# A hybrid mixer and MoE layer: the residual held in PSUM, small expert tiles moved, eleven weight buffers instead of ten

**Profile.** One profiled execution on the slowest core, in us unless ns is written; L12 is line 12 of the kernel. 1 busy time (PEld: TensorE's weight loads), 2 busy tenths in 40 slices (PEclk: granted clock), 3 DMA queues, 4 the chain that ended last, 5 costly groups with the idle time before them and its releaser, 6 DMA issues.

```text
span 1230.5 us, 14432 instructions
## 1 busy us (share of the span) xinstructions
PE 1194.2 (97%) x6200; PEld 601.8 (49%) x6200; DVE 331.8 (27%) x649; ACT 297.6 (24%) x486; POOL 155.3 (13%) x60
## 2 busy tenths in 40 slices
PE   8999999999999999999999999999999999999995
PEld 8989888787333333433333333343333333333332
DVE  4737932353111112211211111211121111111113
ACT  5856544433111111111111111111111111111112
POOL 3563366762000000000000000000000000000000
PEclk9999999999999999999999999999999999999998
DMA  9965345679899999999999999999999999999993
GB/s 275 323 183 170 111 142 200 239 266 370 353 431 426 427 429 427 428 427 427 428 426 429 427 428 427 427 427 428 428 427 429 426 428 428 428 428 426 428 428 156
DMA packets 65379, 454.10 MB, mean 369 GB/s; under 512 B 6528, under 2 KB 27136, under 8 KB 40736
## 3 DMA queue, kind: packets, MB, share of 16 engines
q1 hardware_dynamic: 65312, 453.14, 90.2%
HBM read 452.07 MB, written 1.05 MB: 368 GB/s over the span
## 4 chain that ended last, share of the span: by engine, by line
PE 73%; DMA 19%; DVE 3%; ACT 2%; SPq 1%; POOL 1%; issue 1%; DVEq 0%; ACTq 0%
PE ps L839 27%; DMA buffer<-in_w_gate_up 18%; PE ps L892 16%; PE ps L660 10%; PE ps L637 6%; PE ps L786 3%; PE ps L804 2%; PE ps L806 2%; PE ps L833 2%; PE ps L877 1%; ACT area_b L1097 1%; PE ps L798 1%; DMA ring<-in_w_in 1%; DVE w_lo L1138 1%; POOL w_lo L547 1%
## 5 line engine op out<-in xcount | busy, mean ns | idle before, releaser
L839 PE MATMUL ps<-buffer,area_b 128*64 128x512 f32 x2048 | 463.1, 598 | 14.3 <-DMA buffer<-in_w_gate_up 14.3
L839 PEld LDWEIGHTS ps<-buffer,area_b 128*64 128x64 f32 x2048 | 140.7, 137 | 304.7 <-issue 272.0
L892 PE MATMUL ps<-buffer,area_b 128*64 128x512 f32 x1024 | 228.5, 599 | 3.7
L547 POOL TENSOR_TENSOR w_lo<-ring,w_hi 128x1024 fp32r<-128x1024 f32 x44 | 140.2, 3187 | 132.8 <-ACT w_hi L946 120.1
L1375 DVE TENSOR_SCALAR area_a<-ps 128x512 f32<-128x512 f32 x32 | 22.1, 692 | 449.0 <-PE ps L839 449.0
L892 PEld LDWEIGHTS ps<-buffer,area_b 128*64 128x64 f32 x1024 | 71.0, 138 | 135.7 <-issue 126.7
L1391 DVE SCALAR_TENSOR_TENSOR y_lo<-ps,w_slot,y_hi 128x512 fp32r<-128x512 f32 x64 | 48.1, 751 | 273.8 <-ACT y_hi L1103 242.6
L946 ACT CAST w_hi<-ring 128x2048 fp32r<-128x2048 f32 x43 | 82.1, 1910 | 98.3 <-PE ps L660 61.3
L637 PE MATMUL ps<-a_hi,w_hi 128*128 128x256 f32 x320 | 92.4, 289 | 4.3 <-DVE a_lo L1251 3.6
L637 PE MATMUL ps<-a_lo,w_hi 128*128 128x256 f32 x320 | 91.3, 285 | 0.0
L637 PE MATMUL ps<-a_hi,w_lo 128*128 128x256 f32 x320 | 91.2, 285 | 0.0
(11 more groups left out here) (155 smaller groups left out, 1017.0 us busy)
## 6 DMA issues: line engine op xcount, KB each, us to landing
buffer<-in_w_gate_up SPq DMA_DIRECT2D x128, 2048.0 KB, 31.2
buffer<-in_w_down SPq DMA_DIRECT2D x64, 2048.0 KB, 32.6
ring<-in_w_in SPq DMA_DIRECT2D x32, 1024.0 KB, 6.3
ring<-in_w_conv_out SPq DMA_DIRECT2D x4, 1024.0 KB, 5.1
ring<-in_w_attn_out SPq DMA_DIRECT2D x4, 1024.0 KB, 5.0
ring<-in_w_out SPq DMA_DIRECT2D x4, 1024.0 KB, 5.0
h_tok<-in_x SPq DMA_DIRECT2D x2, 512.0 KB, 4.1
out_hidden<-area_a SPq DMA_DIRECT2D x4, 256.0 KB, 2.6
```

What stands on the lines that cost most here:

```text
L547: pool.tensor_tensor(w_lo[n % AHEAD][:, UNIT // 2:], ring[:, n % RING, UNIT // 2:], w_hi[n % AHEAD][:, UNIT // 2:].bitcast(F32), ALU.subtr ...
L839: mm = pe.matmul(ps[h * SLOTS:(h + 1) * SLOTS, GATE + b, :], xg_t[:, 2 * (u % 2) + r2, (u // 2) * SLOTS:(u // 2 + 1) * SLOTS], buffer_of(i ...
L892: return pe.matmul(ps[h * SLOTS:(h + 1) * SLOTS, Y0 + n, :], act_t[:, r2, v * SLOTS:(v + 1) * SLOTS], buffer_of(it, GU_UNITS + v)[:, lo:lo ...
```

**Starting point.**

| | before |
|---|---|
| median time | 1231.6 us |
| profiled execution: time, span | 1232.32 us, 1230.5 us |
| granted TensorE clock, mean | 0.994 |
| TensorE (PE) busy | 1194.2 us, 97% |
| VectorE, ScalarE, GpSimd busy | 331.8, 297.6, 155.3 us |
| DMA moved | 454.10 MB, mean 369 GB/s |
| chain that ended last | PE 73%, DMA 19%, DVE 3%, ACT 2% |

**Reference program.**

```python
h   = x + w_out(sigmoid(gate_conv) * y_conv + sigmoid(gate_attn) * y_attn)   # 256 x 1024
hn  = rmsnorm(h, norm_ffn_g)
logits = hn @ router_w + router_b                       # 32 experts, top 4, softmax of the four
...
def expert_block(args):                                 # for the tokens of one expert e
    xb, e = args
    gu = xb @ w_gate_up[e] + b_gate_up[e]               # w_gate_up[e]: 1024 x 2048
    gate = jnp.minimum(gu[:, :D_FF], SWIGLU_LIMIT)
    up = jnp.clip(gu[:, D_FF:], -SWIGLU_LIMIT, SWIGLU_LIMIT)
    act = (up + 1.0) * (gate * jax.nn.sigmoid(SWIGLU_ALPHA * gate))
    return act @ w_down[e] + b_down[e]                  # w_down[e]: 1024 x 1024
...
h   = h + sum over the four experts of weight * expert_block
out = rmsnorm(h, norm_final_g)
```

**Patch.** A buffer more is laid out (`BUFFERS` is 11), in the place where h_tok and area_b lie; it is first loaded once h has been copied out, gained and squared. TensorE copies h into the four result banks by products with the identity, in the places of the filler products after the router; biases and scatters add onto it. The small tiles of the expert part move from area_b into area_a and into the constants' table, where the constants are no longer read, and scat_sb and pick lie over small router tensors. At the end ScalarE and VectorE read the result banks directly.

```diff
-BUSY_START, BUSY_LAST, BUSY_STEP, BUSY_TOP, BUSY_SLOTS = 24, 6, 3, 8, 4
+BUSY_START = 24
...
-BUFFERS = 10
+BUFFERS = 11
-BUFFER_ORDER = (8, 2, 3, 7, 0, 9, 1, 4, 5, 6)
+BUFFER_ORDER = (8, 2, 3, 7, 0, 9, 1, 4, 5, 6, 10)
...
+        buffers.append(at(f"buffer{BUFFERS - 1}", where[0], [P, BIG]))
+        h_tok = sb("h_tok", [P, TT, D])
+        area_b = sb("area_b", [P, KC * SEQ])
...
+        scat_sb = at("scat_sb", where[0], [P, TT, P], F32R)
         r_w = sb("r_w", [P, KC, EXPERTS])
...
+        pick = at("pick", where[0], [P, 2, SLOTS])
         logit = sb("logit", [P, TT, EXPERTS + 4])
...
-        act_t = part(area_b, 0, HALF).rearrange("p (c s) -> p c s", c=4)
-        xg_sb = part(area_b, HALF, HALF)
-        xg_t = part(area_b, 2 * HALF, HALF).rearrange("p (c s) -> p c s", c=4)
-        onehot = part(area_b, 3 * HALF, TT * SLOTS).rearrange("p (t s) -> p t s", t=TT)
-        whot = part(area_b, 3 * HALF + TT * SLOTS, TT * P).rearrange("p (t s) -> p t s", t=TT)
+        xg_t = part(area_a, 3 * HALF, HALF).rearrange("p (c s) -> p c s", c=4)
+        xg_sb = gate_sb
+        act_t = sig_sb.rearrange("p (c s) -> p c s", c=4)
+        onehot = tb("causal").rearrange("p (t s) -> p t s", t=TT)
+        whot = tab[:, TABLE["before"][0]:TABLE["ones"][1]].rearrange("p (t s) -> p t s", t=TT)
...
                 load_first(9)
+                sp.wait_ge(h_moved, 1)
+                sp.wait_ge(hg_ready, 2 * TT)
+                sp.wait_ge(squared, 1 + 2 * TT)
+                load_first(10)
...
+            def move_h(t, n):
+                return pe.matmul(ps[:, 4 + 2 * t + n, :], tb("ident"), h_tok[:, t, n * HALF:(n + 1) * HALF],
+                                 start=True, stop=False, skip_group_check=True)
...
             logits(1, 0)
-            keep_busy(BUSY_LAST)
             pe.wait_ge(feat_last, 1)
             logits(1, 1).then_inc(routed, 1)
             pe.wait_ge(table_in, 16)
-            keep_busy(BUSY_TOP)
+            move_h(0, 0)
+            move_h(0, 1)
...
-            keep_busy(BUSY_SLOTS)
+            move_h(1, 0)
             pe.wait_ge(hg_ready, 2 * TT)
...
-                        pe.matmul(ps[:, 4 + 2 * t + n, :], ..., start=True, stop=True)
+                        pe.matmul(ps[:, 4 + 2 * t + n, :], ..., start=False, stop=True, skip_group_check=True)
...
             def flip_gathered(g):
                 if isinstance(g, int) and g == 1:
-                    keep_busy(BUSY_STEP)
+                    move_h(1, 1).then_inc(h_moved, 1)
...
# ScalarE, finish
-                        act.wait_ge(summed, r * (2 * TT) + (2 * t + n + 1))
+                        act.wait_ge(scattered, r * (2 * TT) + (2 * t + n + 1))
-                        act.activation(final[:, t, cols], h_tok[:, t, cols], ACT.Square,
+                        act.activation(final[:, t, cols], ps[:, 4 + 2 * t + n, :], ACT.Square,
...
# VectorE, start: pick_bias(0) goes behind count_most() and weigh(); finish:
-                def add(t, n):
-                    dve.tensor_tensor(h_tok[:, t, cols], h_tok[:, t, cols], ps[:, 4 + 2 * t + n, :],
-                                      ALU.add).then_inc(summed, 1)
...
-                    dve.scalar_tensor_tensor(out=final[:, t, cols], in0=h_tok[:, t, cols],
+                    dve.scalar_tensor_tensor(out=final[:, t, cols], in0=ps[:, 4 + 2 * t + n, :],
...
-                add(0, 0)
-                add(0, 1)
-                add(1, 0)
-                add(1, 1)
```

More of the change, by code:

```diff
@@ L177, in build @@
         arena = where[0]
-        buffers = [sb(f"buffer{i}", [P, BIG]) for i in range(BUFFERS)]
+        buffers = [sb(f"buffer{i}", [P, BIG]) for i in range(BUFFERS - 1)]
         def in_buffer(i, byte=0):
@@ L195, in build @@
         g_fin = at("g_fin", in_buffer(BUFFER_ORDER[GAIN_PLACE]), [P, D])
+        buffers.append(at(f"buffer{BUFFERS - 1}", where[0], [P, BIG]))
+        h_tok = sb("h_tok", [P, TT, D])
+        area_b = sb("area_b", [P, KC * SEQ])
         tab = sb("tab", [P, TABLE_COLS])
-        h_tok = sb("h_tok", [P, TT, D])
         n_tok = sb("n_tok", [P, TT, D])
+        from_a = where[0]
         area_a = sb("area_a", [P, 2 * KC * SEQ])
-        area_b = sb("area_b", [P, KC * SEQ])
-        from_a = where[0] - 4 * KC * SEQ - 4 * 2 * KC * SEQ
-        scat_sb = at("scat_sb", from_a + 4 * (3 * HALF + 2 * SLOTS), [P, TT, P], F32R)
         y_hi = at("y_hi", from_a + 4 * 4 * HALF, [P, 2, HALF], F32R)
@@ L257, in build @@
         sig_sb = part(area_a, 2 * HALF, HALF)
-        pick = part(area_a, 3 * HALF, 2 * SLOTS).rearrange("p (h s) -> p h s", h=2)
+        xg_t = part(area_a, 3 * HALF, HALF).rearrange("p (c s) -> p c s", c=4)
         b_dn = part(area_a, 4 * HALF, D)
@@ L280, in build @@
         MERGED_T, H_T = 4, 4
-        LOGITS, COUNTS, MOST, SPARE_BANK = 1, 0, 7, 4
+        LOGITS, COUNTS, MOST, SPARE_BANK = 1, 0, 1, 3
         ident_in = sem("ident_in")
@@ L312, in build @@
         feat_last = sem("feat_last")
+        h_moved = sem("h_moved")
         hg_ready = sem("hg_ready")
@@ L359, in build @@
         scattered = sem("scattered")
-        summed = sem("summed")
         final_squared = sem("final_squared")
@@ L769, in flip_weights, with add_bias @@
                 mm.then_inc(routed, 1)
-            def start_result():
+            def add_bias():
                 pe.wait_ge(bias_in, 16 * 5)
@@ L776, in start_result @@
                         pe.matmul(ps[:, 4 + 2 * t + n, :], weight_t[0:EXPERTS, t * P:(t + 1) * P],
-                                  b_dn[0:EXPERTS, n * HALF:(n + 1) * HALF], start=True, stop=True)
+                                  b_dn[0:EXPERTS, n * HALF:(n + 1) * HALF], start=False, stop=True,
+                                  skip_group_check=True)
             def gather(g, done):
@@ L801, in flip_gathered, with scatter @@
                 mm.then_inc(xg_flipped, 1)
-            def scatter(t, n, restart=False):
+            def scatter(t, n):
                 pe.matmul(ps[:, 4 + 2 * t + n, :], scat_sb[:, t, :], y_hi[:, n, :],
-                          start=restart, stop=False, skip_group_check=True)
+                          start=False, stop=False, skip_group_check=True)
                 return pe.matmul(ps[:, 4 + 2 * t + n, :], scat_sb[:, t, :], y_lo[:, n, :],
@@ L812, in start @@
                 flip_gathered(g)
[L813 to L816, removed]
             def body(r, e):
@@ L868, in body @@
                 if first_expert:
-                    start_result()
+                    add_bias()
                 else:
@@ L1356, in start @@
                 next_tokens(0)
-                pick_bias(0)
                 if isinstance(r, int):
@@ L1360, in start @@
                     weigh()
+                pick_bias(0)
             def body(r, e):
@@ L1395, in finish @@
             def finish(r):
-                def add(t, n):
-                    cols = slice(n * HALF, (n + 1) * HALF)
-                    dve.wait_ge(scattered, r * (2 * TT) + (2 * t + n + 1))
-                    dve.tensor_tensor(h_tok[:, t, cols], h_tok[:, t, cols], ps[:, 4 + 2 * t + n, :],
-                                      ALU.add).then_inc(summed, 1)
                 def final_mean(t):
@@ L1417, in final_norm @@
                     cols = slice(n * HALF, (n + 1) * HALF)
-                    dve.scalar_tensor_tensor(out=final[:, t, cols], in0=h_tok[:, t, cols],
+                    dve.scalar_tensor_tensor(out=final[:, t, cols], in0=ps[:, 4 + 2 * t + n, :],
                                              scalar=stat[:, 6 + t:7 + t], in1=g_fin[:, cols], op0=ALU.mult,
                                              op1=ALU.mult).then_inc(final_ready, 1)
-                add(0, 0)
-                add(0, 1)
-                add(1, 0)
                 dve.wait_ge(final_gain_in, 16)
                 final_mean(0)
-                add(1, 1)
-                dve.wait_ge(summed, (r + 1) * (2 * TT))
                 final_root(0)
```

**Effect.** New time over old: 0.9908, so faster.

| | before | changed |
|---|---|---|
| median, first comparison | 1232.0 us | 1220.4 us (four runs, 1218.8 to 1220.8) |
| ratio, 95% interval | | 0.9908, 0.9893 to 0.9922 |
| median, second comparison | 1231.7 us (1228.4 to 1234.4) | 1220.7 us (five runs, 1218.3 to 1222.5) |
| ratio, 95% interval | | 0.9917, 0.9902 to 0.9932 |
| profiled execution: time, span | 1232.32, 1230.5 us | 1220.79, 1218.6 us |

What follows compares the result with a forecast made beforehand. The prediction took the weight stream as the limit where the change acts: 1231.6 us, less 4.9 for the eleventh buffer and 0.7 at the end, gives 1226.0 us, range 1223.0 to 1230.0.

Steps and rivals of the forecast that it cites:

- The buffer, 4.9 us forecast: Weight stream: an early 2.10 MB load fits in 3.3 MB of shortfalls, saving 4.9 us at 427 GB/s, all reaching the end.
- The end, "I count 0.7": Kernel's end: ScalarE squares PSUM directly instead of waiting for the add, saving 0.7 us; later adds run beside other work.
- The moves in place of the fillers, "I count 0": After the router: moves of h replace fillers that hold TensorE about as long; cost 0, at worst 1 us.
- The strongest way to the other side: First expert: without six fillers the clock drops, buffers free later, the shortfall grows by the buffer's gain; about 1232 us.

Runs made afterwards that it cites:

- second comparison: The changed kernel run again, beside the kernel before and the changed kernel without the eleventh buffer's load: 1220.7 us, ratio 0.9917; without the load 1226.1 us.
- two other comparisons: Changed kernel without the eleventh buffer's load, against the kernel before: 1226.9 us in the new SBUF order, 1226.2 us in the old order.

**Why the sum came out at half of the measured gain.**

**The main cause.** The gain has two halves of about equal size. Side by side, the kernel took 1231.7 us before, 1220.7 us with the whole change and 1226.1 us with the whole change except the load of the eleventh buffer. The buffer is worth 5.5 us, the rest of the change 5.5 (4.1 and 4.8 in two other comparisons). The forecast gave the buffer 4.9 us and the rest 0.7. The first term was right. The second, everything but the buffer, is where the sum failed: 0.7 us forecast, 4.1 to 5.5 measured. Of that, 2.0 us are found at the end of the kernel; how the remainder is shared out is not shown.

**The buffer, 4.9 us forecast, 5.5 measured side by side: right.** The mechanism was forecast as bytes moved in time that the stream would have lost. It is what the traces show: in the 80 us after the mixing part's last loads the DMA engines moved 406 GB/s with eleven buffers and 380 with ten, at the same mean clock. The difference is 2.08 MB, one buffer of 2.10. With the first load of that buffer held back until TensorE had used its first expert unit, the kernel took 1223.35 us (ratio 0.9937 against 0.9917 for the changed kernel), about 2.5 us more: one gap at 293 GB/s came back and later ones stayed closed. By ratios from two separate comparisons (0.9908 with the load, 0.9960 without) the buffer is worth 6.4 us, so its size is known to about 1 us. All of it reached the end, as forecast, because TensorE was still waiting for weights there; its waits for gate and up weights fell from 14.3 to 9.0 us.

**The end, "I count 0.7": this step failed in size, 2.0 us by the traces.** The forecast counted the adds that ScalarE no longer waits for, and nothing for the stores behind them.
- From the start of the last down products to the last norm's end it was 16.04 or 16.05 us in the three traces of the old code. It is 15.18 us in the new code where no wait lies among them, so the removed adds are worth 0.86 us, near the 0.7. (The profile of the changed kernel itself shows 16.13, with a wait of 0.72 us among them.)
- From there to the end of the span it was 3.5 to 3.65 us in the three old traces and is 2.5 us in the seven new ones: another 1.1 us, forecast as nothing. The slowest store's time from issue to landing fell from 3.1 or 3.2 us to 2.1. Why the stores land sooner was not isolated.

**The moves in place of the fillers, "I count 0": wrong for the first expert's start, open for the time.** The six filler products ahead of the last logits stood on TensorE's own queue, and VectorE had the last features ready before they ended (at 292.28 us, the fillers at 294.67). In the traces, the last mixing loads are followed by the first expert's product after 19.97 to 20.04 us in the old code and after 18.68 or 18.69 us in five of the seven traces of the new. That is 1.3 us. The other two are the one with the fillers put back (20.03) and one in which the clock was 0.89 in that stage (20.08). I had compared the fillers' duration with that of the moves (two moves took 1.96 us, 0.98 each) and not asked which of them the next step waited behind. How much of the 1.3 us reached the end is not settled. Taken out of the kernel before by themselves, the six fillers brought nothing (ratio 0.9997, interval 0.9982 to 1.0012). With ten buffers the stream's first 80 us were hardly better than before (380, 380 and 388 GB/s, against 381, 390 and 382); in the two at 380 TensorE ran at a clock of 0.66 for ten microseconds of the first expert. With eleven buffers, putting the fillers back cost 1.8 to 3.0 us by ratios whose intervals overlap.

**The start, not forecast, and its cause open.** The profile of the changed kernel ends the mixing part 3.2 us earlier (280.40 against 283.63 us). No product of that part was edited. Over ten traces of eight kernels that moment lies between 280.40 and 283.63 us. The clock between 14 and 20 us is 0.72 in some executions and 1.00 in others, of both old and new code, and that is a part of it. The three traces of the old router code average 282.9 us and the seven of the new 281.6. Sorted by that clock, every new trace is still earlier than every old one: at 1.00 it is 280.40 to 281.63 against 282.21 us, at 0.72 it is 282.11 to 282.53 against 282.86 and 283.63. So about 1 us may go with the change, though with one and two old traces that is not shown. The order of the areas in SBUF alone is not it: it left the time at a ratio of 1.0001.

**The rest, added up.** The spans of the three old traces average 1228.3 us, those of the three with ten buffers and all else changed 1223.8, so 4.4 us. About 1.2 us of that lie ahead of the first load that closes the mixing part, and 2.0 us are the end above. The remaining 1.2 us lie between. Some 0.6 us of it come from a single old execution, in which TensorE took 5.35 us for the last expert's fourth unit instead of 3.65, at a granted clock of 0.72 between 1202 and 1208 us. The rest is the stream: its last unit landed 927.9 us after that load in the old code and 927.4 us with ten buffers (means of three). More of the router stage's 1.3 us than that did not show in these traces.

**A late unit near the end is not a gain of the change.** TensorE waited 1.59 to 1.86 us for the last expert's fourth gate and up unit in the old traces and 0.30 to 0.32 us in the new ones. But in the profile of the changed kernel a wait of 0.72 us stands at its last down unit instead, so there the two together fell from 1.73 to 1.03 us, and where the late unit falls differs between traces (see below).

**The strongest way to the other side.** I had said that without the fillers the clock would drop in the first expert and eat the gain. The clock did drop there (0.66 over ten microseconds), but with the fillers put back it dropped as well (0.70), and the kernel took 1223.2 us, not less. In another execution of the changed kernel it did not drop at all. The drop also hurts less with the deeper queue: during it the stream moved 421 GB/s with eleven buffers and 331 with ten.

**What to carry to other kernels.**

When a stream is saturated for the rest of the kernel, price a buffer in bytes: what it holds, divided by the stream's rate, as long as the stream falls short by at least that much earlier and somebody waits for it later. Filler products on a critical engine can hold up what is ready before they end (the first expert started 1.3 us earlier without them here, though what that was worth in the whole time could not be told); compare with what the next step waits for, not with their replacement's duration. And size the last microseconds apart, from the last product to the last store, down to the landing of the stores: 1.1 of the 2.0 us there lay behind the last norm.

**What the runs showed of the hardware that was not expected.**

**Units of weights come late where an instruction packet falls, but most packets delay none.** The profile lists the engines' code on DMA queues of its own: 51 packets of 0.84 MB in all on one of them, so 16 KB each. The Trainium skill, page "Advanced Engine Details and Errata", section "ISA Cache", says that a line of the instruction cache has 16 KB and holds 256 instructions; the packet size agrees. In the kernel before, one fell into the saturated stream just ahead of the last expert's fourth unit. From the DMA view of 1198 to 1200 us:

```profile
q1 hardware_dynamic: 57, 0.82, 96.2%
q8 instruction: 1, 0.02, 3.4%
```

3.4% of 16 engines over 2 us is 1.1 us of one engine, and the unit was waited for 1.73 us instead of the 0.31 of the changed kernel at that place. In the two other traces of the old code the packet lies between 1196 and 1200 us and the wait is 1.59 and 1.86 us. In the seven traces of the new code it lies behind that unit's landing, and the wait is 0.30 to 0.32 us. In two of them a packet precedes the landing of the last down unit instead (1202 to 1204 us in the changed kernel, its wait 0.72 us).

A packet alone does not make a unit late, though. Thirty of them pass between 395 and 1195 us in each of the ten traces. In the profile before, a unit lands 4.89 us after the one ahead of it (median), and in that stretch only three came more than 5.2 us after it: at 561, 768 and 985 us, 6.2 to 6.3 us each, every one with a packet in between. In the second profile of the changed kernel the last such gap, 6.0 us, ended at 1147 us, and the packet between 1194 and 1196 us delayed nothing. Which packets cost something was not found. The change took TensorE from 6200 to 6166 products, which may be what moved the late unit; no run moved a packet by itself.

**The clock goes with much of the scatter.** In the second comparison the kernel before took 1228.4 us with a mean clock of 0.997 and 1234.4 with 0.992; the changed kernel took 1218.3 with 0.999 and 1222.5 with 0.994. In one profiled execution of the changed kernel the first expert ran at 1.00, in another at 0.66 for ten microseconds. So the same code was granted 2.4 GHz throughout in one and 1.2 GHz for part of the stretch in the other. The Trainium skill, page "TensorE: Matmul & The Clock Gate", Part 1, says that the number of matmuls at the low clock varies from run to run of the same kernel. The traces agree: the kernel without the eleventh buffer was profiled twice, and its clock between 14 and 20 us was 1.00 once and 0.72 once. TensorE had been idle before for 2.65 and 2.91 us.
